# Modulation weights in sixteen one-k pieces, split operands for them, and two token tiles multiplied together

## The diff under test

The first 2048 columns of w_ada come as sixteen pieces, each of one k and 1024 columns (512 KB), in a ring of twelve slots with four transfers in flight. Each piece is split: ScalarE makes the high part, VectorE the low part. The nine rows of c are split too, and high and low part stand in one operand (columns 0 to 8 and 32 to 40), so that one pass gives both rows; two matmuls of 512 columns per half piece replace the float32 ones. The high and low rows are added while they are turned onto partitions, by a matmul with a matrix of ones in two places ("pick"). The order of the transfers is new: sample rows, eight pieces, tile 1, eight pieces, the weight of v in eight pieces of one k, tiles 2 and 3, and then the small weights that ScalarE's queue issued before. The turn of x of tiles 0 and 1 moves between the pieces. v of tiles 0 and 1 is multiplied together, k by k. Further on, some semaphores are shared and the output projection's weight comes in four transfers instead of two; the loops of the later stages are the same.

```diff
+        pick = keep("pick", [CLO + NC, NC], F32)
...
+        AV, AH = 12, 4
+        early = Place(nc, big.at - AV * 4 * D, big.at)
+        adaV_at = early.at
+        adaV = early("adaV", [P, AV, D], F32)
+        adaV_lo = Place(nc, adaV_at, big.at)("adaV_lo", [P, AV, D], F32R)
...
+        adaV_hi = [Place(nc, at, END)(f"adaV_hi{i}", [P, D], F32R)
+                   for i, at in enumerate((big.at, big.at + 4 * D, v.at, v.at + 4 * D))]
...
-            def ada_chunk(n, slot, ring):
-
-                wait(sp, ada_mm, n - 3)
-                sp.dma_start(ring[:, slot], w_ada_k[:, :, bass.ds(n * CH, CH)]).then_inc(ada_in[slot], 16)
+            def ada_piece(n):
+                half, k = divmod(n, KD)
+
+                wait(sp, ada_in[n % 4], n // 4 * 16)
+                wait(sp, ada_mm, n - (AV - 1))
+                sp.dma_start(adaV[:, n % AV, :], w_ada_k[:, k, half * D:(half + 1) * D]).then_inc(ada_in[n % 4], 16)
...
-            for n in range(4):
-                ada_chunk(n, n % 4, adaV)
             x_tile(0, 0, 0, False)
-            x_tile(1, 1, 0, False)
-
-            def wv_half(a):
-                k = a * KD // 2
-                sp.dma_start(wv_raw[:, k:k + KD // 2, :], w_in_k[:, k:k + KD // 2, AW:2 * AW]
-                             ).then_inc(w_in_rows[a], 16)
-
-            wv_half(0)
-            for n in range(4, NADA_V):
-                ada_chunk(n, n % 4, adaV)
-            wv_half(1)
+            for n in range(NPIECE):
+                if n == KD:
+                    x_tile(1, 1, 0, False)
+                ada_piece(n)
+
+            for k in range(KD):
+                wait(sp, w_in_rows[k % 4], k // 4 * 16)
+                sp.dma_start(wv_raw[:, k, :], w_in_k[:, k, AW:2 * AW]).then_inc(w_in_rows[k % 4], 16)
+            x_tile(2, 0, 1, False)
+            x_tile(3, 1, 1, False)
...
-            def wv_high(first):
-                for k in range(first, first + KD // 2):
-                    act.wait_ge(w_in_rows[k // (KD // 2)], 16)
+            def wv_high(*ks):
+                for k in ks:
+                    act.wait_ge(w_in_rows[k % 4], 16 * (k // 4) + 16)
                     act.activation(wv_hi[:, k, :], wv_raw[:, k, :], ACT.Copy).then_inc(w_hi_k, 1)
-            x_norm(0, 0, 0, False)
-            wv_high(0)
             act.wait_ge(consts, 3)
-            act.dma_start(wr[:, :, 0:NGR], w_router_grp[0].rearrange("(p k) g -> p k g", k=KD)).then_inc(later_in, 16)
...
             act.wait_ge(pre_cp, 1)
             act.activation(c_high[:, :, 0:NC], cT[:, :, :], ACT.Copy)
             act.activation(c_split[:, :, 0:NC], cT[:, :, :], ACT.Copy).then_inc(c_hi_made, 1)
+            x_norm(0, 0, 0, False)
+
+            def rows_second(half):
+
+                act.wait_ge(ada_mm, (half + 1) * KD)
+                act.activation(rows0[:, half * D + 512:(half + 1) * D], PS[0:CLO + NC, 3 + 2 * half, :], ACT.Copy
+                               ).then_inc(mod_made, 1)
+
+            for n in range(NPIECE):
+                act.wait_ge(ada_in[n % 4], 16 * (n // 4) + 16)
+
+                wait(act, ada_mm, n - (AH - 1))
+                act.activation(adaV_hi[n % AH][:, :], adaV[:, n % AV, :], ACT.Copy).then_inc(ada_hi_made, 1)
+                if n == KD + 1:
+                    x_square(1, 1, 0, False)
+                if n == KD + 2:
+                    rows_second(0)
+                if n == KD + 3:
+                    x_scaled(1, 1, False)
...
-            step(0, 0, 0, False)
-            wv_high(KD // 2)
-            run_steps(act, step, 1, NQ + 1, 4, 8)
+            rows_second(1)
+            wv_high(0, 1)
+            h_high(0, 0, False)
+            wv_high(2, 3)
+            h_high(1, 1, False)
+            wv_high(4, 5, 6, 7)
+            x_norm(2, 0, 1, False)
+            run_steps(act, step, 2, NQ + 1, 4, 8)
...
-            def row_chunk(n):
-
-                dve.wait_ge(ada_mm, n + 1)
-                dve.tensor_copy(rows0[:, n * CH:(n + 1) * CH], PS[0:NC, 2 + n % 4, 0:CH]).then_inc(mod_made, 1)
...
+            def rows_first(half):
+
+                dve.wait_ge(ada_mm, (half + 1) * KD)
+                dve.tensor_copy(rows0[:, half * D:half * D + 512], PS[0:CLO + NC, 2 + 2 * half, :]).then_inc(mod_made, 1)
             def wv_low(k):
                 dve.tensor_tensor(wv_lo[:, k, :], wv_raw[:, k, :], wv_hi[:, k, :].bitcast(F32),
                                   ALU.subtract).then_inc(w_lo_k, 1)
-            for n in range(NADA_V):
-                row_chunk(n)
-                if n >= 3 and n < 7:
-                    wv_low(n - 3)
-            dve.wait_ge(mod_tr, NADA_V)
+            dve.wait_ge(c_hi_made, 1)
+            dve.tensor_tensor(c_split[:, :, CLO:CLO + NC], cT[:, :, :], c_split[:, :, 0:NC].bitcast(F32), ALU.subtract
+                              ).then_inc(c_lo_made, 1)
+            dve.wait_ge(consts, 2)
+            dve.tensor_tensor(pick[:, :], ident[0:CLO + NC, 0:NC], ident[0:CLO + NC, CLO:CLO + NC], ALU.add
+                              ).then_inc(pre_cp, 1)
+            for n in range(NPIECE):
+                dve.wait_ge(ada_hi_made, n + 1)
+                dve.tensor_tensor(adaV_lo[:, n % AV, :], adaV[:, n % AV, :], adaV_hi[n % AH][:, :].bitcast(F32),
+                                  ALU.subtract).then_inc(ada_lo_made, 1)
+                if n == KD + 2:
+                    rows_first(0)
+            rows_first(1)
+            wv_low(0)
+            dve.wait_ge(mod_tr, 2)
...
-            step(0, 0, 0, False)
-            for k in range(KD // 2, KD):
+            h_of(0, 0, False)
+            wv_low(1)
+            h_low(0, 0, False)
+            h_of(1, 1, False)
+            wv_low(2)
+            h_low(1, 1, False)
+            for k in range(3, KD):
                 wv_low(k)
             dve.wait_ge(later_in, LATER)
-            run_steps(dve, step, 1, NQ + 1, 4, 8)
+            run_steps(dve, step, 2, NQ + 1, 4, 8)
...
-            def ada_chunk(slot, ring, uses, bank, col):
-                pe.wait_ge(ada_in[slot], uses * 16 + 16)
+            def ada_piece(n):
+                half, k = divmod(n, KD)
+                pe.wait_ge(ada_lo_made, n + 1)
+                for b in range(2):
+                    cols = slice(b * 512, (b + 1) * 512)
+                    out = PS[0:CLO + NC, 2 + 2 * half + b, :]
+                    pe.matmul(out, c_split[:, k, :], adaV_hi[n % AH][:, cols], start=(k == 0), stop=False)
+                    mm = pe.matmul(out, c_high[:, k, :], adaV_lo[:, n % AV, cols], start=False, stop=(k == KD - 1))
+                mm.then_inc(ada_mm, 1)
+
+            def turn_rows(half):
+
+                pe.wait_ge(mod_made, 2 * half + 2)
+                for m in range(half * KD, (half + 1) * KD):
+                    mm = pe.matmul(PS[:, 6, m * NC:(m + 1) * NC], rows0[:, m * P:(m + 1) * P], pick[:, :],
+                                   start=True, stop=True)
+                mm.then_inc(mod_tr, 1)
+
+            def x_turn(q, looped):
+                sample = not looped and q == 0
+                rows = NS if sample else P
+
+                to = PS[:, 7, XS_AT:XS_AT + KD * NS] if sample else banks(0, 2)
+                wait(pe, x_normed, q + 1)
+                if looped or q >= 2:
+                    wait(pe, h_scaled, q)
                 for k in range(KD):
-                    mm = pe.matmul(PS[0:NC, bank, col:col + CH], cT[:, k, :], ring[:, slot, k, :],
-                                   start=(k == 0), stop=(k == KD - 1))
-                mm.then_inc(ada_mm, 1)
-
-            def turn_rows(n):
-
-                pe.wait_ge(mod_made, n + 1)
-                for m in range(n * CPM, (n + 1) * CPM):
-                    mm = pe.transpose(PS[:, 6, m * NC:(m + 1) * NC], rows0[:, m * P:(m + 1) * P], ident[0:NC, 0:NC])
-                mm.then_inc(mod_tr, 1)
-
-            def x_turn(q, looped):
-                rows = NS if not looped and q == 0 else P
-                wait(pe, x_normed, q + 1)
-                wait(pe, h_scaled, q)
-                for k in range(KD):
-                    mm = pe.transpose(banks(0, 2)[:, k * rows:(k + 1) * rows], xn[0:rows, k * P:(k + 1) * P],
+                    mm = pe.transpose(to[:, k * rows:(k + 1) * rows], xn[0:rows, k * P:(k + 1) * P],
                                       ident[0:rows, 0:rows])
                 mm.then_inc(xT_made, 1)
                 v_products(q, par, looped, 0, range(KD))
                 v_products(q, par, looped, 1, range(KD)).then_inc(v_mm, 1)
-            pe.wait_ge(pre_cp, 1)
-            for n in range(NADA_V):
-
-                wait(pe, mod_made, n - 3)
-                ada_chunk(n % 4, adaV, n // 4, 2 + n % 4, 0)
-                if n:
-                    turn_rows(n - 1)
-            turn_rows(NADA_V - 1)
-            x_turn(0, False)
+            pe.wait_ge(pre_cp, 3)
+            pe.wait_ge(c_lo_made, 1)
+            for n in range(NPIECE):
+                ada_piece(n)
+                if n == 2:
+                    x_turn(0, False)
```

(128 more changed lines are left out.)

15 lines of the change are left out of this document (1 added, 14 removed).

## The program it belongs to

```python
mod = einsum("bd,de->be", silu(c), w_ada) + b_ada        # 9 rows of c, w_ada is 1024 x 6144
sh1, sc1, gt1, sh2, sc2, gt2 = split(mod, 6)
h = rms_norm(x, g_pre_mix) * (1 + sc1) + sh1
z = einsum("btd,dk->btk", h, w_in)                       # u, v, p, ga, gb; w_in is 1024 x 4608
u = gelu(z[..., :1024]);  v = layer_norm(gelu(z[..., 1024:2048]))
merged = sigmoid(ga) * (u * chunk_mix(v)) + sigmoid(gb) * pool_mix(p)
x = x + gt1 * rms_norm(merged @ w_out)
h2 = rms_norm(x) * (1 + sc2) + sh2
f = hier_moe(h2, ...)       # top group of 4, top 2 of its 8 experts, SwiGLU experts of width 128
x = x + gt2 * rms_norm(f)
```

## Baseline

| What | Value |
|---|---|
| median of three runs | 943.53 us (942.83 to 946.8) |
| the profiled execution, own time / span | 943.16 us / 941.5 us |
| mean granted TensorE clock of the profiled execution | 0.948 |
| TensorE (PE) busy over the span | 840.9 us, 89% |
| VectorE (DVE) busy | 506.7 us, 54% |
| ScalarE (ACT) busy | 337.2 us, 36% |
| read from HBM over the span | 147.94 MB |

### Its profile

The page is one execution under the profiler, slowest core; times in us unless marked ns, Lnnn a source line. Parts: engine busy times, 40 slices in busy tenths (PEclk is TensorE's granted clock), DMA queues, the critical chain, the costliest instruction groups (busy, mean ns, idle before and its releaser), DMA issues. The chain is left out here.

```text
span 941.5 us, 13336 instructions
## 1 busy us (share of the span) xinstructions
PE 840.9 (89%) x5016; PEld 726.7 (77%) x5016; DVE 506.7 (54%) x646; ACT 337.2 (36%) x386; POOL 176.6 (19%) x258
## 2 busy tenths in 40 slices
PE   7889999999999999999999889999739999999500
PEld 3358889999999999999999848888638887777300
DVE  0377786483442425153442265475677776766286
ACT  2243321311321313223121132342237766777252
POOL 2023231000000000000000021111244454553232
PEclk9999999999999999999999989999759999999855
DMA  9802214801552351514242266534759999993284
GB/s 339 317 14 70 89 68 142 262 1 57 181 178 100 107 167 56 167 48 157 72 133 98 103 208 204 180 107 160 296 177 322 351 366 346 338 349 139 83 312 192
DMA packets 111132, 166.10 MB, mean 176 GB/s; under 512 B 11911, under 2 KB 83687, under 8 KB 110039
## 3 DMA queue, kind: packets, MB, share of 16 engines
q1 hardware_dynamic: 96183, 137.59, 42.4%
q0 software_dynamic: 10656, 21.53, 6.2%
q10 hardware_dynamic: 4248, 6.38, 1.9%
HBM read 147.94 MB, written 34.40 MB: 194 GB/s over the span
## 5 line engine op out<-in xcount | busy, mean ns | idle before, releaser
L1920 PE MATMUL PS<-hT_hi,w_hi 128*128 128x344 f32 x672 | 146.8, 327 | 0.0
L1920 PE MATMUL PS<-hT_lo,w_hi 128*128 128x344 f32 x672 | 142.8, 321 | 0.0
L1920 PE MATMUL PS<-hT_hi,w_lo 128*128 128x344 f32 x672 | 141.7, 319 | 0.0
L1920 PEld LDWEIGHTS PS<-hT_hi,w_hi 128*128 128x128 f32 x672 | 112.5, 188 | 3.4 <-issue 3.3
L1920 PEld LDWEIGHTS PS<-hT_lo,w_hi 128*128 128x128 f32 x672 | 113.7, 189 | 0.0
L1920 PEld LDWEIGHTS PS<-hT_hi,w_lo 128*128 128x128 f32 x672 | 112.0, 188 | 0.0
L1402 DVE TENSOR_TENSOR w_lo<-wraw,w_hi 128x1024 fp32r<-128x1024 f32 x28 | 34.2, 1221 | 85.1 <-ACT w_hi L1065 85.1
L2138 PE MATMUL PS<-wgu_hi,hgT_hi 128*128 128x256 f32 x256 | 75.6, 295 | 0.0
L1762 DVE TENSOR_TENSOR wgu_lo<-wgu,wgu_hi 128x2048 fp32r<-128x2048 f32 x32 | 73.3, 2290 | 3.9 <-ACT wgu_hi L1233 3.8
L2138 PE MATMUL PS<-wgu_hi,hgT_lo 128*128 128x256 f32 x256 | 72.9, 285 | 0.0
L2138 PE MATMUL PS<-wgu_lo,hgT_hi 128*128 128x256 f32 x256 | 72.8, 284 | 0.0
(11 more groups left out here) (249 smaller groups left out, 1471.0 us busy)
## 6 DMA issues: line engine op xcount, KB each, us to landing
ada_raw<-in_w_ada_dram SPq DMA_DIRECT2D x16, 1024.0 KB, 7.1
wgu<-in_w_exp_gate_dram SPq DMA_DIRECT2D x32, 512.0 KB, 6.0
wgu<-in_w_exp_up_dram SPq DMA_DIRECT2D x32, 512.0 KB, 12.6
wd<-in_w_exp_down_dram SPq DMA_DIRECT2D x32, 512.0 KB, 17.3
wraw<-in_w_in_dram SPq DMA_DIRECT2D x28, 512.0 KB, 6.8
adaV<-in_w_ada_dram SPq DMA_DIRECT2D x8, 1024.0 KB, 10.7
yg<-expert_outs SPq DMA_DIRECT2D x8, 1024.0 KB, 6.5
merged<-mg POOLq DMA_DIRECT2D x8, 516.0 KB, 3.0
```

The lines of the kernel that those rows point to most:

```text
L1920: mm = pe.matmul(PS[:, REGION[region] + t, 0:THIRD], a[hslot][:, k, :], b[:, k, t * THIRD:(t + 1) * THIRD], start=(k == 0 and j == 0), sto ...
```

## Expected

TensorE was taken to bound the kernel after the front: tiles 0 and 1 done at 59.5 us against 71.2, 11.7 less some 2.5 for stalls leaves about 9; 943.5 - 9 = 934.5 us, range 930 to 941.

## Measured

The kernel now needs 0.63% more time.

The changed kernel takes 951.13 us (median of six runs, 950.01 to 955.27) where the kernel before takes 944.51 us (941.3 to 946.8) beside it: ratio 1.0063, 95% interval 1.0042 to 1.0083. It is slower by 6.6 us; 934.5 was forecast. The profiled execution took 951.35 us, its span is 949.7.

A forecast was written before the change was run, and what follows sets the result against it.

The forecast's parts named there:

- the pieces' products end at 29 us and the first v product is at 34: Modulation at the front: last piece's products at 29 us; after copy, turn and h, first v product at 34, before 42.35.
- The transfers: Modulation: 8.4 MB of pieces take 21 us at 400 GB/s, 1.3 more for tile 1, about 3 until the first lands.
- ScalarE: Modulation: ScalarE rounds the sixteen pieces in 16.7 us, barely keeping the pace of the transfers.
- tiles 0 and 1 are done at 59.5 us against 71.2, that is 11.7 us, less 2.5 for stalls: v stage: tiles 0 and 1 finish 11.7 us earlier; some 2.5 off for VectorE stalls and cold clock leaves about 9.
- 2.5 us for stalls: v stage: some 2.5 us taken from the 11.7 us gain for stalls on VectorE and a cold clock.
- later stages keep their order and their TensorE-bound pace, so nearly all of it reaches the end: Stages after tiles 0 and 1: nearly all of the 9 us gain reaches the end, 943.5 - 9 = 934.5 us.
- the 9 us forecast: Whole kernel: about 9 us gained, from 943.5 to 934.5 us.
- The stretch from the first v product to the end of tile 1: v stage, 34 to 59.5 us: TensorE held until about 39.5, then 84 matmuls 18.8 us and turn of tile 2 1.0.
- The strongest way to the other side: Modulation and v: gaps halve the clock, modulation needs up to 28.6 us, v starts cold, VectorE contention eats the rest: 945 us.

## Afterwards

### Why the prediction was wrong

**The main cause.** The change is slower (1.0063 of the time before, 1.0042 to 1.0083) mainly because TensorE multiplies the sample tile and the first token tile together, k by k, so that the first result and the turn of tile 2 behind it come late. With nothing but that order taken back in the changed kernel it took 943.92 us, 0.9974 of the kernel before: 0.89% less. With every buffer at its old address, the joint order took 949.79 us (1.0045) and the order one tile after the other 940.45 us (0.9938): 1.07%, some 10 us, for the order of 96 products that are the same in both and the place of the turn of tile 2 among them. The second loss is a small new buffer in front of all others, which moved them by 64 bytes.

**How the order costs it.** Together, both tiles are complete late and at nearly the same time: the sample tile at 60.5 us instead of 54.5. Two engines stood still for it. ScalarE's next instruction is the GELU of that tile, and it waited 6.76 us. VectorE was idle from 51.1 to 61.7 us, waiting for the turn of tile 2, which TensorE has behind the sample tile's last product. The later of the two holds is the second: the GELU was over at 61.8 us, but ScalarE then waited another 2.43 us for h of tile 2, and the norm of tile 3 stands behind the split of that h in its program. So TensorE had finished tile 1 at 65.5 us and had nothing to do: 3.02 us idle, then a stretch at a granted clock of 0.50 (1.2 GHz). The turn of tile 4 started at 83.30 us, no earlier than before (82.95 and 81.45 in two executions). With only the order taken back, VectorE's pause was 3.6 us, the GELU did not wait, and TensorE had no idle stretch behind tile 1; with the old addresses too, the turn of tile 4 started at 76.57 us. No run moved the turn of tile 2 alone. Its scaled x was ready at 52.7 us, so it could have come earlier in the joint order as well; by the rows that would have spared at most the 2.43 us at this place (an estimate), and the wait for the GELU would have stayed.

**Why it costs more later.** By the rows, the work around TensorE needs more per tile than TensorE's 11.78 us; no run tests this by itself: with the old addresses and the joint order the loads of x went out at 85.87, 98.57, 111.02 and 123.48 us, about 12.5 us apart, each behind the store of an earlier v in the same queue. One tile after the other they were still 12.2 to 12.6 us apart (78.60, 91.16, 103.37, 115.71), but a lead hides this for the nine tiles. The joint order used the lead up: TensorE waited for the scaled x at 105.90, 118.31 and 130.92 us, 0.25 to 0.61 us each time, and its turns were 12.2 to 12.6 us apart. One tile after the other kept them 11.77 apart to the end. With the old addresses in both, the first projection started at 153.4 us against 146.1: 7.3 us, of which 5.4 were there at the turn of tile 4. The rest up to the span's 9.0 us comes in later stages and lies within their spread between executions.

**The step "the pieces' products end at 29 us and the first v product is at 34".** Wrong by 6: the last product began at 34.90 us, the first v product at 40.54, only 1.8 us ahead of the kernel before (42.35) where 8.35 was forecast. Three terms were too small.

- The transfers. The sum had 3 us until the first piece lands, a term that no row showed, and so 25.3 us for the last. The first piece was issued at 2.0 us and none of the first four landed in less than 4.6; the last was issued at 22.8 us and landed about 5.9 later, near 28.7.
- ScalarE. It was put at 16 x 1.044 = 16.7 us, but it had more in the same stretch: it starts its first piece at 9.74 us, behind the sample tile's norm, waits 2.0 us in four places for TensorE, whose first products start 0.43 us apart, and has the norm of tile 1 and a copy of rows between the pieces. From 20 to 30 us it is busy without a pause. TensorE is busy for 2.82 of the 4 us from 26 to 30 and waits for the low parts; the last of these is made at 31.84 us.
- TensorE's own order. The turns of the first rows and of tile 1 (29.55 to 32.3 us) stand ahead of the last three pieces, whose products then run from 32.28 to 35.1. Without these turns the last piece's products, 0.93 us, would have followed the last low part and ended near 32.8, an estimate from these rows.

Nor was the clock certain: in one execution with the same modulation code the last pieces ran at a granted clock of 0.50 and the rows were copied at 38.99 us instead of 35.33.

**The step "tiles 0 and 1 are done at 59.5 us against 71.2, that is 11.7 us, less 2.5 for stalls".** Wrong in its kind. The end of tile 1 was 65.5 us, 6 us late as the start was; so 5.7 us were won by that point. But the end of tile 1 was not the moment that counts. The first products of tile 2 began at 70.34 us, against about 72 in the kernel before, and at the lower clock, 0.43 us apart until 74.3, so that tile 2 took 12.96 us up to the turn of tile 4 where a tile takes 10.75. The sum compared the end of one tile with the start of a steady state and never asked what VectorE and ScalarE had done for tile 2 by then. 2.5 us for stalls was mis-sized: the wait for the turn of tile 3 and the slow products behind it took all of the 5.7 us and 0.35 more (83.30 against 82.95).

**The step "later stages keep their order and their TensorE-bound pace, so nearly all of it reaches the end".** Not true either, by something that the sum did not look at. The change puts a small matrix ("pick", 36 bytes in each partition, 64 reserved) in front of nearly all other buffers. These 64 bytes alone, in the kernel before, made it 1.0026 (1.0012 to 1.0041) times as long, 2.1 us by the medians, and blocks of the projections landed 7.8 us after their issue instead of 6.9. In the changed kernel, taking the shift back brought the ratio from 1.0063 to 1.0045, where the intervals overlap, and with the order undone from 0.9974 (0.9959 to 0.9989) to 0.9938 (0.9921 to 0.9955), where they do not. By the addresses that the program gives out, the block buffers start at multiples of 256 bytes before and 64 bytes behind one after it. The Trainium skill, page "DMA: Bandwidth & Descriptors", section "How a descriptor splits into AXI transactions", says that the first transaction of a descriptor that does not start at a multiple of 256 bytes starts at the 256-byte boundary below it, and that the bytes before the start are fetched but unused; it says so of reads, while here the written side moved. By its rule, a piece of 512 bytes (one k of a block in one partition) would go from two transactions to three, an estimate. The traces agree in direction only: the queue was busy 7% more per MB, not half more. That this is the mechanism is not shown, since only one shift was tried. Nor is it shown which wait turns slower landing into 2 to 3 us; no stage stands out of the spread between executions. The v stage did not keep its pace either: in the changed kernel the turns of tiles 7 and 8 are 12.7 us apart instead of 11.78.

**What was right.** With the two losses taken back the kernel is 0.9938 of the kernel before, 5.9 us less by the medians, two thirds of the 9 us forecast. So the rest of the change gains time; which part is due to the pieces and which to the new order of transfers no run tells. The stretch from the first v product to the end of tile 1 was also right: 25.5 us were forecast and 25.0 measured, against 28.8 before. The strongest way to the other side named a halved clock, a cold start of v and contention in VectorE's order, for 945 us. In the changed kernel's trace the lower clock came in three places, by the spacing of the products: the first pieces (12.2 to 16.4 us), the first v products (40.5 to 43.5) and behind tile 1 (70.3 to 74.3). In that trace the modulation's products were 0.43 us apart only at its start, and what ate the rest was the wait behind the sample tile, which that passage does not name.

### What to carry to other kernels

- When two tiles are interleaved, both results come late. Look at which engine has the first result next in its program order, and what stands behind it: that work waits too. TensorE's own next turn is part of it.
- A stage that starts earlier is worth what its next steady state starts earlier. Take the sum to the first tile of the steady pace, with all engines' work for it, and ask whether the steady pace is one engine's own or lives on a lead (here 12.5 us around TensorE's 11.78).
- A small new buffer belongs behind the large ones or in memory that is free at the time, and the landing times of unchanged transfers are worth a look after any change of layout.

### What the runs showed of the hardware

- A move of all later buffers by 64 bytes made the landing of 512 KB blocks some 0.9 us longer, repeatedly: between 152 and 540 us, 6.9, 6.9, 7.1 and 7.0 us in four traces with the old addresses, 7.8, 7.9, 7.9 and 8.0 in four with the shift. Before the move these blocks start at multiples of 256 bytes, behind it 64 bytes after one; no other distance was tried.
- TensorE's first products of the modulation, behind 6.2 us of idleness, start 0.42 to 0.43 us apart from 12.18 to 16.4 us and 0.23 us apart from 17.9 on, while the windows from 12 to 18 us show a granted clock of 1.00. The Trainium skill, page "TensorE: Matmul & The Clock Gate", section "Wait — 56ns, not 53.3ns?", gives 426.7 ns between 512-column products for a cold array and 215.7 for a warm one. The cold spacing agrees with it, and 0.23 us is some 7% above the warm one; the granted clock of a window missed that stretch, so the spacing is the surer sign.
- Two executions of the same kernel differed by 4.5 us between the first projection and the last expert product (731.0 and 735.5). Nearly all of it was in the experts, 182.3 and 186.4 us. A difference of that size between two single traces in the expert stage says nothing.
